# Expert rows gathered in two halves in three of five steps, the second by the computed weight

### Which function is being tuned?

```python
def peer_ffn(h, w_query, sub_keys1, sub_keys2, expert_u, expert_v):
    ...
    gate = jax.nn.softmax(top_s, axis=-1)
    ...
        u = jnp.take(expert_u, ic, axis=0)
        act = jax.nn.gelu(jnp.einsum('cd,ced->ce', xc, u).astype(jnp.float32), approximate=False)
        vv = jnp.take(expert_v, ic, axis=0)
        return jnp.einsum('ce,ced->cd', (gc * act).astype(vv.dtype), vv)
```

### What does the change do?

In three of five steps (of the first 128, in step 4 and in the odd ones from 5 on) the row is fetched as two halves of 4 KB from the same table seen as half rows. The first half (u) is fetched as before. The second (v) is issued four places later in GpSimd's program, with an index that VectorE picks: a list filled with an index past the table, in which a conditional copy puts the real index where the weight is not zero. The whole-row steps use four of the old buffers, the split ones three first-half and three second-half buffers; from step 119 on each kind has one more. The indices of a head are now kept in three forms (row, first half, second half), for four heads. The first three split steps take the plain index for their second half.

```diff
+            kept = slice(g % self.HEADS_KEPT * TOPK, g % self.HEADS_KEPT * TOPK + TOPK)
+            if g >= self.HEADS_KEPT:
+                self.places_read(dve, g - self.HEADS_KEPT)
+            dve.tensor_scalar(self.gates[:, t, mine], self.near, self.den[:, :], None, ALU.mult).then_inc(self.head_ready, 1)
+            dve.wait_ge(self.head_ready, 4 * g + 1)
             if g == 0:
-                dve.tensor_copy(self.idx[:, t, mine], self.expert).then_inc(self.head_ready, 1)
-                dve.tensor_scalar(self.gates[:, t, mine], self.near, self.den[:, :], None, ALU.mult).then_inc(self.head_ready, 1)
-                return
-            dve.tensor_scalar(self.gates[:, t, mine], self.near, self.den[:, :], None, ALU.mult).then_inc(self.head_ready, 1)
-            dve.wait_ge(self.head_ready, 2 * g + 1)
-            do(dve.tensor_scalar(self.beyond, self.gates[:, t, mine], 0.0, float(N_KEYS * N_KEYS), ALU.is_equal, ALU.mult))
-            settled()
-            dve.tensor_tensor(self.idx[:, t, mine], self.expert, self.beyond, ALU.add).then_inc(self.head_ready, 1)
+                dve.tensor_copy(self.both[:, kept], self.expert).then_inc(self.head_ready, 1)
+            else:
+                do(dve.tensor_scalar(self.beyond, self.gates[:, t, mine], 0.0, self.BEYOND, ALU.is_equal, ALU.mult))
+                settled()
+                dve.tensor_tensor(self.both[:, kept], self.expert, self.beyond, ALU.add).then_inc(self.head_ready, 1)
+            dve.wait_ge(self.head_ready, 4 * g + 2)
+            dve.tensor_scalar(self.upper[:, kept], self.both[:, kept], 2.0, None, ALU.mult).then_inc(self.head_ready, 1)
+            dve.tensor_scalar(self.lower[:, kept], self.both[:, kept], 2.0, 1.0, ALU.mult, ALU.add).then_inc(self.head_ready, 1)
...
+    parted = lambda n: n >= 4 and (n == 4 or n % 2 == 1) if n < HK else n % 5 not in (1, 3)
+    parted_no = {n: i for i, n in enumerate(n for n in range(N) if parted(n))}
+    PICKED = 3 * TOPK
...
+    SWITCH, LAG = 119, 4
...
+    def placed(steps, early, late):
+        before = [n for n in steps if n < SWITCH]
+        at = {n: early[i % len(early)] for i, n in enumerate(before)}
+        order = [early[(len(before) + i) % len(early)] for i in range(len(early))] + late
+        at.update({n: order[i % len(order)] for i, n in enumerate(n for n in steps if n >= SWITCH)})
+        return at
+
+    OWN_H = 2 * OWN
+    joint_at = placed([n for n in range(N) if not parted(n)], [0, 2, 4, 6], [OWN_H])
+    upper_at = placed([n for n in range(N) if parted(n)], [8, 9, 10], [OWN_H + 2])
+    lower_at = placed([n for n in range(N) if parted(n)], [11, 12, 13], [OWN_H + 3])
...
+                def place_free(p, before):
+                    if before in vector_no:
+                        pool.wait_ge(vector_added, vector_no[before] + 1)
+                    elif before is not None:
+                        pool.wait_ge(slot_free, by_tensor(before))
+                    elif p >= OWN_H:
+                        pool.wait_ge(ring.used, first + 3)
+
+                def gather_first(n):
                     if n == OWN - 3:
                         pool.wait_ge(later_summed, 1)
-                    if n == OWN - 1:
+                    if n % TOPK == 0:
+                        pool.wait_ge(topk.head_ready, 4 * (n // TOPK) + 4)
+                    at = kept_at(n)
+                    if not parted(n):
+                        p = joint_at[n]
+                        place_free(p, joint_earlier[n])
+                        pool.sem_inc(pool_gate, 1)
+                        pool.indirect_dma_start(rows[p // 2], None, table, bass.IndirectOffsetOnAxis(both_idx[:, at:at + 1], 0),
+                                                bounds_check=N_KEYS * N_KEYS - 1, oob_is_err=False).then_inc(arrived[p], 16)
+                        return
+                    p = upper_at[n]
+                    if upper_earlier[n] is not None:
+                        pool.wait_ge(dotted, upper_earlier[n] + 1)
+                    elif p >= OWN_H:
+                        pool.wait_ge(ring.used, first + 3)
+                    pool.sem_inc(pool_gate, 1)
+                    pool.indirect_dma_start(half_row(p), None, parts_table, bass.IndirectOffsetOnAxis(upper_idx[:, at:at + 1], 0),
+                                            bounds_check=2 * N_KEYS * N_KEYS - 1, oob_is_err=False).then_inc(arrived[p], 16)
+
+                def gather_lower(n):
+                    p, at = lower_at[n], kept_at(n)
+                    if parted_no[n] == 0:
                         pool.wait_ge(act_emptied, at_unit[("raw_scores", 1, 0)] + 1)
                         pool.wait_ge(later_rooted, 2)
-                    if n % TOPK == 0:
-                        pool.wait_ge(topk.head_ready, 2 * (n // TOPK) + 2)
-                    if earlier[n] in vector_no:
-                        pool.wait_ge(vector_added, vector_no[earlier[n]] + 1)
-                    elif earlier[n] is not None:
-                        pool.wait_ge(slot_free, by_tensor(earlier[n]))
-                    elif j >= OWN:
-                        pool.wait_ge(ring.used, first + 3)
+                    place_free(p, lower_earlier[n])
+                    if lower_earlier[n] is None and p < OWN_H:
+                        index = lower_idx[:, at:at + 1]
+                    else:
+                        pool.wait_ge(index_picked, parted_no[n] + 1)
+                        index = picked[:, n % PICKED:n % PICKED + 1]
                     pool.sem_inc(pool_gate, 1)
-                    pool.indirect_dma_start(rows[j], None, core.dram["uv"],
-                                            bass.IndirectOffsetOnAxis(idx[:, t, column:column + 1], 0),
-                                            bounds_check=N_KEYS * N_KEYS - 1, oob_is_err=False).then_inc(arrived[j], 16)
-                pool.wait_ge(pool_gate, N)
+                    pool.indirect_dma_start(half_row(p), None, parts_table, bass.IndirectOffsetOnAxis(index, 0),
+                                            bounds_check=2 * N_KEYS * N_KEYS - 1, oob_is_err=False).then_inc(arrived[p], 16)
+
+                for m in range(N + LAG):
+                    if m < N:
+                        gather_first(m)
+                    if m >= LAG and parted(m - LAG):
+                        gather_lower(m - LAG)
+                pool.wait_ge(pool_gate, N + len(parted_no))
...
+                def blank(at, n=TOPK):
+                    dve.memset(picked[:, at:at + n], BEYOND).then_inc(index_blank, 1)
+
+                def pick_index(n):
+                    if not parted(n):
+                        return
+                    at, j = kept_at(n), n % DEPTH
+                    dve.wait_ge(weighed, n + 1)
+                    dve.wait_ge(index_blank, max(1, n // TOPK))
+                    dve.copy_predicated(picked[:, n % PICKED:n % PICKED + 1], weight[:, j:j + 1].bitcast(U32),
+                                        lower_idx[:, at:at + 1]).then_inc(index_picked, 1)
...
-                    dve.wait_ge(arrived[slot_of(n)], landed[n])
+                    if parted(n):
+                        dve.wait_ge(arrived[upper_at[n]], upper_landed[n])
+                    else:
+                        dve.wait_ge(arrived[joint_at[n]], joint_landed[n])
                     if n >= DEPTH:
                         dve.wait_ge(gelued, n - DEPTH + 1)
                     if n >= 1:
                         dve.wait_ge(dotted, n)
-                    u = rows[slot_of(n)][:, 0:D]
-                    dve.scalar_tensor_tensor(out=products[:, :], in0=u, scalar=1.0, in1=hN[:, t % 2, :], op0=ALU.mult, op1=ALU.mult,
+                    dve.scalar_tensor_tensor(out=products[:, :], in0=upper_of(n), scalar=1.0, in1=hN[:, t % 2, :], op0=ALU.mult, op1=ALU.mult,
                                              accum_out=dot[:, j:j + 1]).then_inc(dotted, 1)
+                    if n >= 1:
+                        pick_index(n - 1)
+                    if n % TOPK == 0 and n >= 2 * TOPK:
+                        dve.wait_ge(slot_free, by_tensor(n - TOPK - 1))
+                        blank((n + TOPK) % PICKED)
...
+                    if n - DEPTH in parted_no:
+                        act.wait_ge(index_picked, parted_no[n - DEPTH] + 1)
...
+                            pe.wait_ge(arrived[lower_at[n]], lower_landed[n])
                         pe.wait_ge(diagonal, n + 1)
                         for half in range(2):
-                            mm = pe.matmul(bank[2 * (t % 2) + half][:, :], diag[:, j, :], rows[slot_of(n)][:, D + half * S:D + half * S + S],
+                            mm = pe.matmul(bank[2 * (t % 2) + half][:, :], diag[:, j, :], lower_of(n)[:, half * S:half * S + S],
```

More of the change, by code:

```diff
@@ L2227, with __init__ @@
     PARTS = 16
-    def __init__(self, core, st, sc, idx, gates, scratch, iota):
-        self.sc, self.idx, self.gates, self.iota = sc, idx, gates, iota
+    HEADS_KEPT = 4
+    BEYOND = float(2 * N_KEYS * N_KEYS)
```

(60 more changed lines are left out.)

### What does the profiler show before the change?

The page is one execution under the profiler, slowest core; times in us unless marked ns, Lnnn a source line. Parts: engine busy times, 40 slices in busy tenths (PEclk is TensorE's granted clock), DMA queues, the critical chain, the costliest instruction groups (busy, mean ns, idle before and its releaser), DMA issues. The chain is left out here.

```text
span 2513.5 us, 41279 instructions
## 1 busy us (share of the span) xinstructions
PE 2169.6 (86%) x14238; PEld 1179.7 (47%) x14238; DVE 1604.5 (64%) x3764; ACT 1153.9 (46%) x2885; POOL 952.8 (38%) x692
## 2 busy tenths in 40 slices
PE   6998699788898889887777877878889997899998
PEld 5774588574443334322232322222258755633335
DVE  7796677448787777776767767677568876410002
ACT  4537554435444454444434544444354345343344
POOL 0000221114554655666666666666600300133332
PEclk9999899899999999999999999999999998899999
DMA  8842100339999999999999999999957413499995
GB/s 339 310 157 94 40 21 21 135 132 384 406 401 410 414 419 417 418 415 417 407 403 394 416 413 412 386 409 413 417 200 244 144 36 117 170 362 379 359 365 198
DMA packets 152338, 753.41 MB, mean 300 GB/s; under 512 B 28632, under 2 KB 46696, under 8 KB 71401
## 3 DMA queue, kind: packets, MB, share of 16 engines
q0 software_dynamic: 87552, 523.01, 51.4%
q1 hardware_dynamic: 63570, 225.47, 23.9%
q10 hardware_dynamic: 1008, 2.29, 0.2%
HBM read 821.23 MB, written 18.88 MB: 334 GB/s over the span
## 5 line engine op out<-in xcount | busy, mean ns | idle before, releaser
L2894 PE MATMUL bank<-expert_rows,diagonals 128*128 128x512 f32 x1604 | 781.8, 614 | 174.2 <-ACT diagonals L2719 172.9
L2541 POOL DMA_INDIRECT expert_rows<-in_uv,expert_idx x426 | 630.8, 1481 | 425.0 <-PE bank L2894 160.9
L2601 DVE SCALAR_TENSOR_TENSOR dot_products<-expert_rows,h_rows 128x1024 f32<-128x1024 f32 x426 | 521.7, 1225 | 286.7 <-DMA expert_rows<-in_uv,expert_idx 285.2
L2894 PEld LDWEIGHTS bank<-expert_rows,diagonals 128*128 128x128 f32 x1604 | 278.4, 190 | 627.7 <-ACT diagonals L2719 410.9
L2709 ACT ACTIVATE expert_act<-expert_dot 128x1 f32<-128x1 f32 x512 | 103.6, 202 | 648.1 <-DVE dot_products L2601 644.1
L2719 ACT ACTIVATE diagonals<-ident,expert_weight 128x128 f32<-128x128 f32 x512 | 205.4, 401 | 16.8
L2894 PE MATMUL bank<-weight_slots,diagonals 128*128 128x512 f32 x344 | 167.2, 612 | 38.5 <-ACT diagonals L2719 38.5
L4378 DVE TENSOR_TENSOR hidden<-hidden,bank 128x256 f32<-128x256 f32 x24 | 10.1, 421 | 241.3 <-ACT hidden L4235 241.3
L2541 POOL DMA_INDIRECT weight_slots<-in_uv,expert_idx x86 | 129.6, 1506 | 80.5 <-PE bank L2894 41.2
L2715 ACT ACTIVATE expert_weight<-expert_act,expert_gate 128x1 f32<-128x1 f32 x512 | 150.8, 295 | 16.9 <-ACT expert_act L2709 0.3
L2601 DVE SCALAR_TENSOR_TENSOR dot_products<-weight_slots,h_rows 128x1024 f32<-128x1024 f32 x86 | 105.3, 1225 | 59.7 <-DMA weight_slots<-in_uv,expert_idx 59.4
(11 more groups left out here) (659 smaller groups left out, 3812.8 us busy)
## 6 DMA issues: line engine op xcount, KB each, us to landing
expert_w<-in_experts SPq DMA_DIRECT2D x55, 1024.0 KB, 9.9
expert_w_more<-in_experts SPq DMA_DIRECT2D x41, 1024.0 KB, 8.9
x<-in_ada_rows SPq DMA_DIRECT2D x32, 512.0 KB, 4.6
weight_slots<-in_w_in SPq DMA_DIRECT2D x8, 1536.0 KB, 9.8
mod_rows<-in_ada_rows SPq DMA_DIRECT2D x11, 1024.0 KB, 6.6
mixed<-in_ada_rows SPq DMA_DIRECT2D x10, 1024.0 KB, 4.9
weight_slots<-in_w_in SPq DMA_DIRECT2D x4, 2048.0 KB, 10.1
weight_slots<-in_att_bias SPq DMA_DIRECT2D x8, 1024.0 KB, 7.0
```

Source lines behind the costliest of these rows:

```text
L2541: pool.indirect_dma_start(rows[j], None, core.dram["uv"], bass.IndirectOffsetOnAxis(idx[:, t, column:column + 1], 0), bounds_check=N_KEYS ...
L2601: dve.scalar_tensor_tensor(out=products[:, :], in0=u, scalar=1.0, in1=hN[:, t % 2, :], op0=ALU.mult, op1=ALU.mult, accum_out=dot[:, j:j + ...
L2894: mm = pe.matmul(bank[2 * (t % 2) + half][:, :], diag[:, j, :], rows[slot_of(n)][:, D + half * S:D + half * S + S], start=column == 0, sto ...
```

### How fast was the old version?

| what | before |
|---|---|
| time, median of 3 | 2514.8 us |
| profiled execution, its own time | 2515.28 us |
| its span | 2513.5 us |
| PE (matmul) busy | 2169.6 us, 86% |
| DVE busy | 1604.5 us, 64% |
| ACT busy | 1153.9 us, 46% |
| POOL busy | 952.8 us, 38% |
| DMA queue q0 (the gathers), whole kernel | 87552 packets, 523.01 MB, 51.4% of the engines' span |

### What was predicted before the run?

The prediction took GpSimd's gather issues as the limit: 2.06 us plus a 0.5 us hold, so 2.55 us a step instead of 2.49 over 512 steps, adding about 30 us: 2545 us, range 2440 to 2630.

### Faster or slower?

Change in run time: +9.9%.

The changed kernel takes 2761.99 us (median of four runs, 2761.11 to 2767.07) against 2513.55 us for the kernel before in the same comparison: a ratio of 1.0992, 95% interval [1.0973, 1.1011]. It is 248 us slower.

What follows compares the result with a forecast made beforehand.

Steps and rivals of the forecast that it cites:

- Transfers set the pace before, and the change would take some 13% of their bytes: Gathers' stage: DMA engines full at 405 GB/s; with some 42% of weights zero, bytes fall 13%, transfers alone wanting 2.18 us.
- GpSimd's 1.6 issues a step, each 0.99 + 0.3 us and one hold of 0.5 us a step, need 2.56 us: GpSimd in the gathers' stage: 1.6 x 1.29 = 2.06 us, plus one hold of about 0.5 us, is 2.56 us a step.
- The round trip of four steps, 9.6 us or 2.4 us a step before queueing: Shrunken lookahead: two issues (2.6), a landing of at least 5.8 us and a dot product (1.2) lie in four steps.
- So 2.56, the larger of the two: Gathers' stage: a step takes 2.55 us instead of 2.49 over 512 steps, adding about 30 us.
- The way to the other side: Issues slip between dot products, shorter transfers set 2.35 us a step, 72 us off; faster by over 0.2%: chance 0.34.
- Everything outside this stage stays: The kernel outside the gathers' stage, 512 steps from about 559 to 1836 us, keeps its time.
- the hold of an issue by a dot product: GpSimd issue begun just inside a dot product takes 1.90 us, not 0.99; about 0.5 us a step (zero to 0.92).

### Why was the prediction wrong?

The main cause of the slowdown is the wait for the picked index in GpSimd's order of issues. Taken away, with a fixed third of the second halves left out in place of the picked ones and so nearly the same bytes (475.9 for 466.7 MB), it gave back 162 of 248 us: the kernel took 2600.4 us instead of 2762.0. With the wait kept and the second half issued five places behind the first instead of four, GpSimd's second halves waited 24 us for dot products instead of 141, and the kernel took 2711.8 us; with three places they waited 358 us, and it took 3020.0 us. A second half that must wait for the computed weight stops all gathers behind it, the first halves of later steps too, so the transfers run dry: 310 GB/s instead of 405, although the changed kernel had 56 MB less to move. Half rows are not slow by themselves: with every one fetched and no wait for the pick the transfers ran at 397 GB/s.

Point by point:

- **Transfers set the pace before, and the change would take some 13% of their bytes.** Right. The DMA engines were full at 405 GB/s; 523 MB became 467, 11% less, as 38% of the second halves that might have gone stayed away, by packets, where 42% was estimated. None of it turned into time. With no second half fetched at all, and all waits kept, the kernel still took 2707.8 us.
- **GpSimd's 1.6 issues a step, each 0.99 + 0.3 us and one hold of 0.5 us a step, need 2.56 us.** Nearly right as a bound. In 1250 to 1750 us an issue took 1.24 us in the mean (349 / 281), which is 0.4 us of holds in a step. Without the wait for the pick GpSimd was filled, 496 of 500 us, at (1913.3 - 559.3) / 511 = 2.65 us a step. With empty gathers added to the kernel before it was 2.55 us, and that kernel took only 2542.3 us: 28 us for the issues by themselves.
- **The round trip of four steps, 9.6 us or 2.4 us a step before queueing.** The path was right and its size too low. It was priced with the shortest landing of a whole row, 5.8 us, and nothing for queueing; in the changed kernel whole rows took 8.0 us in the median, and 8.0 in place of 5.8 makes 11.8 us, 2.95 us a step. The trip read from the timeline is like it: 8.04 us from the issue of a whole row at 1509.37 us to its dot product, 1.37 for that and the pick, 0.86 more until the second half is issued, 1.29 to the next first half, together 11.56 us for four steps or 2.89 each. Trips through a half row are shorter, as halves landed in 6.3 us, and only 31 of 106 second halves waited for a dot product. With three places instead of four, where the issues filled only 269 + 235 x 0.3 = 339 of 500 us of GpSimd, a step took (2327.8 - 559.5) / 511 = 3.46 us, so three of them are 10.4 us.
- **So 2.56, the larger of the two.** This is the step that failed. With the round trip at 2.4 us, under the 2.56 of the issues, GpSimd's waits for the pick were put at nothing. They aren't: GpSimd issues in program order, while it waits for a pick it issues nothing, and it has no spare time in which to catch up. In 1250 to 1750 us of the changed kernel 281 issues with their gaps fill 349 + 281 x 0.3 = 433 us, and the waits for dot products add 65 us beside those gaps (74.7 - 31 x 0.3): 498 of 500. Over the whole stage the step took 2.96 us, 0.4 more than the forecast, and 0.4 x 512 is 205 of the 217 us by which 2545 us was off.
- **The way to the other side, 2443 us, with transfers that set the pace at 2.35 us a step.** It didn't come: the transfers were no longer full. No row gives the 2.35; the prediction's own figure for the transfers was 2.18 us.
- **Everything outside this stage stays.** Right to a few us: from the last dot product of the gathers' buffers to the end it was 679 us before and 686 us after. The last wait of VectorE for TensorE, 11.1 us instead of 4.9, is 6 of these 7 us.

The remaining 86 us, without the wait for the pick, are 28 us for the issues, as the empty gathers show, and 58 us for the rest of the change. Part of it is a wait at the ends of the four blocks of tokens. TensorE now runs behind, as it waits for second halves to land, and VectorE, five steps into the next block, waits for the last result of the block before: 34.0 us in four waits instead of 4.9 in one, and 28.8 us in the kernel without the wait for the pick. That these 24 us more (28.8 - 4.9) are part of the 58 is only argued from the sums; no run took them away, and what the rest is stays open.

One term of the prediction was the hold of an issue by a dot product. In the kernel before, a gather begun 0.18 us inside a dot product took 1.90 us, where one clear of it took 0.99, and a dot product begun 0.04 us after a gather took 1.22 us, as always. The Trainium skill, page "SBUF — State Buffer", section "Who interferes with whom", says that a VectorE instruction with two SBUF inputs contends with a GpSimd instruction that reads SBUF, that the lock on the shared ports is exclusive, and that the order of issue decides which of the two blocks. The trace agrees for the gather that came second, with 1.90 us. It does not agree for the dot product that came second: its 1.22 us show no block.

### What carries over to other kernels?

A queue that one engine fills in program order has only one lookahead, that of its slowest entry: an issue that must wait for a computed value also stops the issues behind it that need none. Before splitting a transfer to save bytes, follow the issuing engine's order once round, and count the steps that lie in the trip (three, four and five gave 3020, 2762 and 2712 us here). Price such a trip with a typical landing (8.0 us here) and not with the shortest (5.8). Where two limits of nearly the same size share an engine, don't take the larger; the waits of one can come on top of the work of the other, as here, and the range should hold that.

### What did the runs show of the hardware?

- A row that the bounds check drops still costs the queue a packet of 4 bytes, of 9 ns. With no second half fetched, 21762 packets of 4096 bytes fewer and 21762 packets of 4 bytes more ran than in the changed kernel. The empty gathers, of rows of 64 bytes, left packets of 32 bytes instead, 16 for the 128 rows of each. Dropping rows saves GpSimd nothing: an issue of an empty gather still took 1.00 us in the median.
- The share of the DMA engines' busy time isn't a measure of bytes. At 0.88 the changed kernel moved 310 GB/s, where a share of 1.00 was 405 before. Its packets of 4096 bytes took 159 ns in the median and 187 in the mean, those of 8192 bytes 309 and 362; with every half fetched the means were 166 and 331. What stretched the few long ones was not tried.
- TensorE's granted clock fell from 1.00 to 0.91 (a mean of its two levels, 2.4 and 1.2 GHz) in the stretches in which it waited more for rows, and its 128x512 matmuls on `expert_rows` went from 617 to 665 ns. TensorE waited for second halves 131 of 500 us there, so the slower matmuls are hardly what set the pace.
